# An eighth panel buffer in a streaming-encoder layer on eight cores

**Profiler page.** One profiled execution on the slowest core, in us unless ns is written; L12 is line 12 of the kernel. 1 busy time (PEld: TensorE's weight loads), 2 busy tenths in 40 slices (PEclk: granted clock), 3 DMA queues, 4 the chain that ended last, 5 costly groups with the idle time before them and its releaser, 6 DMA issues.

```text
span 834.0 us, 14354 instructions; the slowest of 8 cores (827.1 to 835.0 us)
## 1 busy us (share of the span) xinstructions
PE 719.9 (86%) x6394; PEld 404.7 (49%) x6394; DVE 237.8 (29%) x360; ACT 177.3 (21%) x294; POOL 47.8 (6%) x46
## 2 busy tenths in 40 slices
PE   5999999999999999998999999997666666666565
PEld 3877879455655555564465786442222212212111
DVE  3749856864413332113710341200000000000000
ACT  4474844032322111021200112210000000000000
POOL 0445321000000000000000000000000000000000
PEclk9999999999899999999999999999999999999999
DMA  8965647998487998999999999999999999999995
GB/s 264 333 197 182 173 156 224 289 333 268 147 275 257 332 347 261 308 339 322 344 344 346 333 336 342 344 344 322 343 342 344 333 339 340 342 344 332 331 347 187
DMA packets 44396, 250.00 MB, mean 300 GB/s; under 512 B 3952, under 2 KB 4080, under 8 KB 17840
## 3 DMA queue, kind: packets, MB, share of 16 engines
q1 hardware_dynamic: 43744, 246.14, 88.7%
q0 software_dynamic: 448, 2.88, 1.1%
q10 hardware_dynamic: 144, 0.08, 0.0%
HBM read 248.83 MB, written 0.26 MB: 299 GB/s over the span
## 4 chain that ended last, share of the span: by engine, by line
PE 58%; DMA 35%; DVE 5%; ACT 1%; issue 1%; SPq 0%; ACTq 0%; DVEq 0%
PE st L492 20%; DMA ring<-in_panels 13%; PE mb L521 7%; PE st L464 6%; DMA MTT<-in_panels 5%; DMA hn<-in_panels 4%; DMA ring<-in_out_panels 4%; DMA vT<-in_out_panels 4%; DMA vecs<-in_panels 4%; PE st L895 4%; PE st L550 2%; PE st L552 2%; PE st L551 2%; PE st L648 2%; PE st L475 2%; DMA hn<-in_x 2%
## 5 line engine op out<-in xcount | busy, mean ns | idle before, releaser
L492 PE MATMUL st<-ring,vecs 128*64 128x512 f32 x344 | 83.3, 611 | 28.8 <-DMA ring<-in_panels 28.3
L1665 DVE TENSOR_TENSOR chain<-st,vecs 128x256 f32<-128x256 f32 x11 | 4.7, 425 | 231.3 <-ACT vecs L1280 231.3
L492 PE MATMUL st<-ring,hn 128*64 128x512 f32 x272 | 69.0, 614 | 0.2 <-issue 0.2
L464 PE MATMUL st<-hn,ring 128*128 128x256 f32 (+1 forms) x288 | 53.7, 346 | 10.3 <-DMA ring<-in_panels 9.6
L492 PEld LDWEIGHTS st<-ring,vecs 128*64 128x64 f32 x344 | 23.0, 139 | 78.0 <-issue 42.3
L970 ACT ACTIVATE by_tokens<-st,rs 128x512 f32<-128x512 f32 x23 | 15.8, 687 | 197.9 <-PE st L492 197.9
L970 ACT ACTIVATE by_tokens<-st 128x512 f32<-128x512 f32 (+1 forms) x34 | 19.8, 583 | 177.9 <-PE st L492 175.0
L464 PEld LDWEIGHTS st<-hn,ring 128*128 128x128 f32 x288 | 46.1, 197 | 18.4 <-DMA ring<-in_panels 9.6
L550 PE MATMUL st<-whi,xhi 128*128 128x512 f32 x128 | 51.3, 401 | 2.3 <-DVE wlo L1334 1.8
L552 PE MATMUL st<-wlo,xhi 128*128 128x512 f32 x128 | 49.9, 390 | 0.0
L551 PE MATMUL st<-whi,xlo 128*128 128x512 f32 x128 | 49.9, 390 | 0.0
(11 more groups left out here) (345 smaller groups left out, 960.8 us busy)
## 6 DMA issues: line engine op xcount, KB each, us to landing
ring<-in_panels SPq DMA_DIRECT2D x133, 1024.0 KB, 14.6
vecs<-in_panels SPq DMA_DIRECT2D x25, 1024.0 KB, 22.0
MTT<-in_panels SPq DMA_DIRECT2D x14, 1024.0 KB, 28.8
kT<-in_panels SPq DMA_DIRECT2D x11, 1024.0 KB, 21.9
vT<-in_panels SPq DMA_DIRECT2D x11, 1024.0 KB, 19.1
hn<-in_panels SPq DMA_DIRECT2D x10, 1024.0 KB, 32.2
ring<-in_out_panels SPq DMA_DIRECT2D x8, 1024.0 KB, 34.4
gates<-in_panels SPq DMA_DIRECT2D x6, 1024.0 KB, 32.9
```

What stands on the lines that cost most here:

```text
L464: last = mm(dst(i), w[:, (i * kd + k) * P:(i * kd + k + 1) * P], moving(k), start=k == 0, stop=k == kd - 1)
L492: last = mm(b[halves[k % 2], :], tokens(k), w[:, k % KW * NC:(k % KW + 1) * NC], start=k < 2, stop=k >= kd - 2)
```

**Timings so far.**

- time, median of three: 837.12 us (836.69 to 837.54)
- profiled execution: its time: 837.25 us
- profiled execution: span of the slowest core (core 1): 835.0 us
- spans of the eight cores: 827.1 to 835.0 us
- granted TensorE clock, means of the cores: 0.991 to 1.000
- TensorE matmul busy: 719.9 us (86%)
- VectorE, ScalarE busy: 237.8 us (29%), 177.3 us (21%)
- moved by DMA: 250.00 MB, mean 300 GB/s

**Reference program.**

```python
hn = rms_norm(h, norm_mix)
q, k, v, p_rwkv, gates = split(hn @ w_in)
o_att = window_sink_attention(rope(q), rope(k), v, sinks) @ w_att_o
o_rwkv = rwkv7_time_mix(p_rwkv, ...) @ w_rwkv_o      # a recurrence over the tokens
h = h + (sigmoid(g_att) * o_att + sigmoid(g_rwkv) * o_rwkv) @ w_mix_out
h = h + memory_cross_attention(rms_norm(h), rms_norm(mem), w_xq, w_xkv, ..., w_xo)
h = h + swiglu(rms_norm(h), w_ffn_in, w_ffn_out)     # hidden width 5632
```

**Change tried.** The ring gets an eighth buffer, and panel numbers in `JOINS` that were written as constants go up by one. Six small tensors lose their own memory: the integer positions lie in `lg`, the sine table and the float positions in the tail of `X`, the small statistics `ln` and `sm` in the reset mask's columns of `cst`, `akT` and `avT` in `lw`, and `vnat` is `avT` itself.

```diff
--- before.py
+++ after.py
@@ -60,7 +60,7 @@
 
 TILES = 16
 PW = TILES * P
-RING = 7
+RING = 8
 BANKS = 4
 
 
@@ -164,8 +164,8 @@
 
 
 JOINS = [used_before("bonus") + RING + n for n in (1, 2, 3)] + [used_before("w0") + RING + n for n in (4, 5)]
-JOINS += [AT_PANEL["mix"][-1] + 13, AT_PANEL["xv"][2] + 14, AT_PANEL["xv"][3] + 14, AT_PANEL["xv"][3] + 15,
-          AT_PANEL["xo"][-1] + 16]
+JOINS += [AT_PANEL["mix"][-1] + 14, AT_PANEL["xv"][2] + 15, AT_PANEL["xv"][3] + 15, AT_PANEL["xv"][3] + 16,
+          AT_PANEL["xo"][-1] + 17]
 LATE = len(JOINS)
 SLOT, BEFORE = [], []
 _held = {}
@@ -257,10 +257,9 @@
         lvl = sb("lvl", LEVELS, CH, dt=I32)
         side = sb("side", 1, dt=I32)
         band = sb("band", 1)
-        posi, posf = sb("posi", P, dt=I32), sb("posf", P)
-        trig = sb("trig", 2, P)
         rs = sb("rs", S)
         lw, lg = sb("lw", 2, S + 1), sb("lg", 2, CH + 1)
+        posi = lg[:, :, :].rearrange("p a b -> p (a b)")[:, 0:P].bitcast(I32)
         kT, vT = sb("kT", PAIRS, S + 1), sb("vT", PAIRS, S + 1)
         vecs = sb("vecs", 5, PAIRS, S)
         A1, A2, A3, A4, tmp = (vecs[:, n, :, :] for n in range(5))
@@ -277,11 +276,12 @@
         chain = sb("chain", PAIRS * 9, CH)
         b_nat = chain[:, 0:PAIRS * 3, :]
         nrb, nrk, state, wsb, usb, yc = (chain[:, PAIRS * n:PAIRS * n + PAIRS, :] for n in range(3, 9))
-        ln, sm = sb("ln", 4, PAIRS), sb("sm", 4, PAIRS)
-        akT, avT = sb("akT", 2, P), sb("avT", 2, P)
+        ln, sm = (cst[:, n:n + 4 * PAIRS].rearrange("p (a b) -> p a b", a=4) for n in (C_RESET, C_RESET + 4 * PAIRS))
+        akT, avT = (lw[:, :, :].rearrange("p a b -> p (a b)")[:, n * 2 * P:(n + 1) * 2 * P].rearrange("p (a b) -> p a b", a=2)
+                    for n in range(2))
         by_tokens = sb("by_tokens", 2, NC)
         last_rows = sb("last_rows", 1)
-        vnat, oT = sb("vnat", 2, P), qT
+        vnat, oT = avT, qT
 
 
         flat = lambda ap: ap.rearrange("p a b -> p (a b)")
@@ -296,6 +296,7 @@
         late34 = vecs[:, 3:5, :, :].rearrange("p a b c -> p (a b c)")
         x_squares = mem_squares = cut(late34, 0, KD * S, KD)
         ang, turns, red = Xf[:, 0:P], cut(Xf, P, 2 * P, 2), cut(Xf, 3 * P, 2 * P, 2)
+        trig, posf = cut(Xf, 5 * P, 2 * P, 2), Xf[:, 7 * P:8 * P]
         gf = flat(gates[:, :, :])
         aqk, arot, probsT = gf[:, 0:768], gf[:, 768:1536], cut(gf, 1024, 1024, 8)
         scores_sb = cut(Xf, 0, 8 * P, 8)
@@ -396,7 +397,7 @@
                 if n == 0:
                     pool.dma_start(lvl[:, :, :], a["level_masks"]).then_inc(s["mask_in"], 16)
                 elif n == 1:
-                    pool.dma_start(posi[:, :], a["positions"].broadcast_to([P, P])).then_inc(s["pos_in"], 16)
+                    pool.dma_start(posi, a["positions"].broadcast_to([P, P])).then_inc(s["pos_in"], 16)
                 elif n == 2:
                     pool.dma_start(band[:, :], a["band"]).then_inc(s["band_in"], 16)
                 elif n == 3:
@@ -1143,7 +1144,7 @@
             act.wait_ge(s["qk_ms"], 1)
             go(aqk, aqk, ACT.Sqrt).then_inc(s["qk_root"], 1)
             act.wait_ge(s["trig_arg"], 1)
-            go(trig[:, :, :], red, ACT.Sin).then_inc(s["trig_ready"], 1)
+            go(trig, red, ACT.Sin).then_inc(s["trig_ready"], 1)
             fills_before("v_T")
             b = done("v_T")
             copy(flat(vnat[:, :, :]), b[:, 0:2 * P]).then_inc(s["vnat_out"], 1)
@@ -1443,8 +1444,8 @@
             dve.wait_ge(s["pos_in"], 16)
             dve.wait_ge(s["const_in"], 16)
             v_.tensor_tensor(last_rows[:, :], stack[:, 31:32], stack[:, 63:64], ADD).then_inc(s["last_rows"], 1)
-            link(v_.tensor_copy(posf[:, :], posi[:, :]))
-            link(v_.tensor_scalar(ang, posf[:, :], freq, None, MUL))
+            link(v_.tensor_copy(posf, posi))
+            link(v_.tensor_scalar(ang, posf, freq, None, MUL))
             v_.tensor_scalar(turns[:, 0, :], ang, 1 / TWO_PI, 0.25, MUL, ADD)
             link(v_.tensor_scalar(turns[:, 1, :], ang, 1 / TWO_PI, None, MUL))
             whole = 1.5 * 2.0 ** 23
```

**Outcome.** Faster: a run takes 0.57% less time than it did.

The changed kernel takes 832.4 us (median of four runs) against 837.33 us; the ratio is 0.9943, with a 95% interval of 0.9927 to 0.9960, so the change takes off 4.8 us (3.3 to 6.1). The profiled execution took 831.47 us, its slowest core (core 3) 829.4 us, and the eight cores 824.0 to 829.4 us.

What follows compares the result with a forecast made beforehand. TensorE and the serial recurrence were taken to bound the kernel up to about 390 us, transfers after that. One term, one panel of lead, gave -3.0 us: 834.1 us, with 8 chances in 10 between 832.6 and 836.9.

Steps and rivals of the forecast that it cites:

- The lead at the last stop: By 390 us an eighth buffer lets one more panel land: 1,048,576 bytes, about 3.1 us at 340 GB/s; 2.9 us idle there.
- Nothing gives this lead back: After 390 us the queue keeps its extra depth and later areas join one panel later at the same events; -3.0 us stays.
- TensorE's own work stays as it is: Whole kernel: the change leaves TensorE's work unaltered, so no term was added for it to the -3.0 us.
- has more time than it needs: Up to about 390 us TensorE and the serial recurrence set the pace and the transfer queue has time to spare; no size.
- The rival, moved tensors that delay a step or an area released later: Late-released areas or recurrence steps delayed a few us cost the lead and more: about 839 us; slower by over 0.2%, 0.07.

Runs made afterwards that it cites:

- the early part alone: The changed kernel with eight buffers up to panel 45, then seven and the old joins; 842.46 us, ratio 0.9959 to the kernel before.

**Why the change made it faster, and by more than was forecast.**

The forecast was 834.1 us (832.6 to 836.9) from one term, a lead of one panel at the last stop of the transfers. Measured were 832.4 us, 4.8 us below before where 3.0 were forecast. The main cause is the eighth buffer; with the small tensors moved and seven buffers left, the time was 0.9986 and 1.0008 of before on two chips, both intervals with 1 inside. The buffer acts at two places: it gives the transfers one panel of lead at their last stop, near 380 us, and it takes away a wait of TensorE near 160 us, which the forecast put at nothing.

- **The lead at the last stop: right in place, and in size as far as the runs can tell.** The forecast said that the transfers run short of free buffers near 380 us, while TensorE sits in the recurrence, and that one more panel can have landed by then. At 380 us the cores stood at 98.0 MB before and at 99.1 MB after; 1.05 MB at 339 GB/s are 3.1 us. With the buffer brought in only from panel 45 on, which keeps this lead alone, the kernel took 842.88 us where the one with seven buffers and the same moves took 845.1 us: 2.2 us less by these medians, 2.7 by the ratios.
- **"Nothing gives this lead back": right.** From 400 to 800 us the panels moved at 338.7 GB/s before and 338.8 after, and what was ahead at 400 us (1.56 MB, 4.6 us) is the gain of the end. The Trainium skill (DMA: Bandwidth & Descriptors, section Specifications) gives a limit of about 358 GB/s for a core's share of HBM; the trace agrees, as all eight cores stay at 94 to 95% of it through this half of the kernel.
- **"TensorE's own work stays as it is", and the queue "has more time than it needs" up to 390 us: this is the step that failed.** The work stays, but TensorE's waits do not. Near 160 us it uses the panels of the `aq` weights in 1.8 us each (three in 5.32 us on core 5), while a panel takes 3.1 us to move at 339 GB/s, so it eats up the panels that lie ready and has to wait for the first panel of the `xg` weights, the next in order. With seven buffers 17 of 24 cores, in three executions, waited 0.3 to 3.6 us there (1.2 us in the mean of all 24); with eight, in three executions, none of 24. On three of the 17 cores TensorE also ran at half clock for a few us right after the wait; the last section has the rows. Without the wait TensorE comes sooner to the point at which it frees the panels that the transfers wait for near 380 us. Over the 64 cores of all eight traces, 1 us of this wait makes the first `rwkv_o` matmul, near 387 us, 1.1 us later (a least-squares fit that leaves 0.4 us; its other terms are the start of the `aq` matmuls, the time at half clock and the later idle time). So this time goes into the end in full, on top of the lead. 3.1 and 1.2 are 4.3 us, inside the interval of 3.3 to 6.1.
- **What hid it.** The rows read were those of the slowest core, core 1, and on this core that matmul had no wait; cores 0, 2, 5 and 7 waited 1.0 to 1.6 us. A stretch with TensorE at 10.00 of 10 us on one core was taken for the same on all. That the transfers had no time to spare there can be read even on core 1, before the change (us, busy us of each engine, granted clock, DMA share, GB/s):

```profile
150.00:200.00 50.00, 50.00 (x585) 23.72 (x584) 35.42 (x54) 11.04 (x19) 0.00 (x0) 1.00 1.00 318
```

The DMA share is 1.00 there, which is no time to spare. The Trainium skill (Perfetto Trace Analysis, Optimization Strategy) advises looking for the gaps within a stretch and says that repeated ones can come from too few buffers; here too few buffers were the cause as well, though the gap is a single one, 1.61 us on core 5.

- **The rival, moved tensors that delay a step or an area released later, with 839 us: did not happen.** The moves alone are neutral, and by the diff every late area still waits for the event it waited for before.

The slope the other way tells the same. With six buffers the kernel before took 7.4 us more: TensorE was 3.4 us later at its last `att_o` matmul, near 390 us, as every core now waited near 160 us (3.7 us in the mean), and by the end another 3.6 us had come on top, about the lost panel of lead.

How the gain divides shows in the spans of the cores, averaged over the eight cores and over the 7 to 11 executions of each kernel on one chip, means that are good to about 0.5 us. With the small tensors moved and seven buffers the mean span was 838.4 us; with an eighth buffer from panel 45 on 835.7; with eight up to panel 45 and seven from there on 837.0; with eight throughout 834.8. So the lead takes 2.2 to 2.7 us off the mean core, and the early part 0.9 to 1.4 us, about the wait that goes away; each of these differences is good to about 0.7 us.

What stays open is why the time, which is that of the slowest core, gains more than the mean core: by the ratios the early part alone took 2.3 us less than the moves alone. On this chip the slowest core ended 4.2 us behind the mean of the cores in both kernels that have the early wait of seven buffers, and 3.3 and 2.8 us behind it in the two that do not. That fits a wait of 0 to 3.6 us that falls on some cores and spares others, but no run shows that this is the reason. Nor is all of TensorE's earliness in the first pair of traces explained: it is 2.0 us ahead at the last `att_o` matmul, of which 0.8 come at `xg`; the rest lies in a gap of the recurrence of 0 to 1.7 us, which differs from core to core in both kernels, and in one core's clock, and neither is shown to come from the change.

**What to carry to other kernels.**

In this kernel a deeper ring of prefetched panels was worth its bytes divided by the rate at the last moment when the transfers stand still; as far as these runs show, the stops before that one added nothing of their own. To this came the wait of the consuming engine ahead of that moment which the depth took away. Both must be read: the first in the stretch before the transfers are busy to the end, the second at each place where the consumer uses panels faster than they move. In a program of many cores whose transfers run freely, read the second on all cores, as the slowest one may have been spared the wait by chance.

**What the runs showed of the hardware.**

The rate of panels in the stretch bound by transfers differed by 1% between the chips: from 400 to 800 us it was 335.1 to 335.9 GB/s in the four runs on one chip, where the kernel before took 845.73 us, and 338.7 to 339.1 GB/s in the other executions, beside which it took 837.33 and 837.35 us, for all kernels alike. 1% of the 430 us of such transfers is by estimate 4.3 us, half of the difference.

Single cores show TensorE at half its clock, 1.2 GHz instead of 2.4, for a few us at different places in each execution. With eight buffers up to panel 45, core 4 in 220 to 232 us (us, busy us of each engine, granted clock, DMA share, GB/s):

```profile
220.00:232.00 12.00, 12.00 (x143) 9.81 (x138) 4.41 (x12) 2.66 (x5) 0.00 (x0) 0.72 0.46 168
```

The same stretch on core 0 of the same execution:

```profile
220.00:232.00 12.00, 12.00 (x167) 9.21 (x168) 4.96 (x12) 4.46 (x8) 0.00 (x0) 1.00 0.58 175
```

Core 4 was granted 0.72 of full speed there and core 0 all of it, with the same program and TensorE busy throughout on both. From the start of one group of matmuls (line 739) to that of a later one (line 769) core 4 took from 224.10 to 235.91 us and core 0 from 224.68 to 233.39 us, 3.1 us less.

The half clock also followed the early wait. In the five traces with fewer than eight buffers near 160 us, eight of the 40 cores were granted 1.2 GHz for a few us between 165 and 173 us, each during or right after waits of 2.0 to 4.3 us in total; other cores with waits as long kept 2.4 GHz. None of the 24 cores with eight buffers there fell. With the small tensors moved and seven buffers, the first `xg` matmuls and the next step of the recurrence on core 3, which was granted 0.50 in 167 to 170 us:

```profile
166.81 1.98 PE L633 MATMUL st<-ring,hn 128*64 128x256 f32 x8 [2.41 <-DMA ring<-in_panels]
...
171.53 1.15 PE L522 MATMUL mb<-vecs 64*64 64x64 f32 x32
```

The same on core 4 of that execution, which was granted 1.00 there:

```profile
165.57 1.08 PE L633 MATMUL st<-ring,hn 128*64 128x256 f32 x8 [2.09 <-DMA ring<-in_panels]
...
168.73 1.15 PE L522 MATMUL mb<-vecs 64*64 64x64 f32 x32
```

4.7 us passed between the two on core 3 and 3.2 us on core 4: where the clock fell, about 1.6 us came on top of the wait itself.
